# A hybrid attention and gMLP trunk on 8 cores: paired stick-breaking scores, other fillers at the layer boundaries, and index weights fetched ahead of x

### What does this kernel compute?

```python
proj = a @ w_in_even[i]
qa, ka, va, qi, ki, wi, qb, kb, vb = jnp.split(proj, split_points, axis=-1)
...
z = jnp.einsum('bqhd,bshd->bhqs', qb, k).astype(jnp.float32) * (HEAD_DIM ** -0.5)
log_fail = jnp.where(strict, jax.nn.log_sigmoid(-z), 0.0)
after = lax.cumsum(log_fail, axis=3, reverse=True) - log_fail
a = jnp.where(strict, jnp.exp(jax.nn.log_sigmoid(z) + after), 0.0)
return jnp.einsum('bhqs,bshd->bqhd', a.astype(v.dtype), v)
```

### Which lines change?

`z` takes a pair of heads: it waits until both heads of the pair before are subtracted, and issues its four matmuls with the two halves of the array in turn. PE runs both halves of `turn` that stood around the second z behind it. `keep_warm` becomes three runs of fillers of 8, 8 and 4 bf16 matmuls of 512 columns, with a wait for `y_squared` and one for the first `hg_done` between them, in place of 14 f32 matmuls of 128 columns. SP issues `w_idx[k]` ahead of `xT[k]`.

```diff
-WARM = 14
+FILL = (8, 8, 4)
...
+                    sp.dma_start(self.w_idx[:, k, :], io["w_idx"][:, k, :]).then_inc(self.idx_landed[k], 16)
                     sp.dma_start(self.xT[:, k, :], io["xT"][k]).then_inc(self.x_landed[k], 16)
-                    sp.dma_start(self.w_idx[:, k, :], io["w_idx"][:, k, :]).then_inc(self.idx_landed[k], 16)
...
-                def z(h):
-                    m, e = h // 2, h % 2
+                def z(m):
                     pe.wait_ge(q["kb_copied"], 2 * m + 2)
-                    if h == 0:
+                    if m:
+                        pe.wait_ge(q["sub_done"], 2 * m)
+                    else:
                         pe.wait_ge(q["va_copied"], NT)
-                        pe.wait_ge(q["q_copied"], 1)
-                    elif h == 1:
+                        pe.wait_ge(q["v_copied"], NT)
                         pe.wait_ge(q["q_copied"], 2)
-                        pe.wait_ge(q["v_copied"], NT)
-                    else:
-                        pe.wait_ge(q["sub_done"], h - 1)
-                    rows = slice(HD * e, HD * (e + 1))
                     for c in range(2):
-                        ins = pe.matmul(self.ps[:, 2 + 2 * e + c, :], self.qb[rows, m, :],
-                                        self.kb[rows, m, c * HALF:(c + 1) * HALF], start=True, stop=True)
-                    ins.then_inc(q["z_ready"], 1)
+                        for e in range(2):
+                            rows = slice(HD * e, HD * (e + 1))
+                            ins = pe.matmul(self.ps[:, 2 + 2 * e + c, :], self.qb[rows, m, :],
+                                            self.kb[rows, m, c * HALF:(c + 1) * HALF], start=True, stop=True)
+                            if c:
+                                ins.then_inc(q["z_ready"], 1)
...
-                    z(2 * m)
+                    z(m)
                     if m:
                         turn(2 * m - 2, 1)
-                    z(2 * m + 1)
-                    if m:
                         turn(2 * m - 1, 0)
                         pv(2 * m - 2)
...
-                def keep_warm():
-                    for _ in range(WARM):
-                        pe.matmul(self.ps[:, 1, 0:P], self.ones[:, :], self.ident[:, :], start=True, stop=True)
+                def filler(n):
+                    moving = self.vis[:, 0:HALF // 2].bitcast(BF16)
+                    for _ in range(n):
+                        pe.matmul(self.ps[:, 1, :], self.ident_bf[:, :], moving, start=True, stop=True)
+
+                def keep_warm(b):
+                    filler(FILL[0])
+                    pe.wait_ge(q["y_squared"], 2 * b + 2)
+                    filler(FILL[1])
+                    pe.wait_ge(q["hg_done"], QUARTERS * b + 1)
+                    filler(FILL[2])
```

More of the change, by code:

```diff
@@ L959, in _ @@
                          lambda i: turn_feat(0, 3) if i == 2 else None)
-                keep_warm()
+                keep_warm(0)
                 out_rows(1, G_D0, NFB, ff_chunk(0), ffn(0, G_F0, 1))
-                keep_warm()
+                keep_warm(1)
                 def turn_uv(j):
@@ L994, in _ @@
                 out_rows(2, G_GO, 8, uv_chunk, lambda i: turn_uv(i + 1) if i in (1, 2) else None)
-                keep_warm()
+                keep_warm(2)
                 out_rows(3, G_D1, NFB, ff_chunk(1), ffn(1, G_F1, 3))
```

### Where does the old version spend its time?

How to read it: one execution, slowest core, us unless ns; L and a number is a source line. 1 busy time by engine, 2 the same in 40 slices (tenths; PEclk the granted TensorE clock), 3 DMA queues, 4 the chain that set the end, 5 groups by cost and what they waited for, 6 DMA issues and landing times.

```text
span 524.7 us, 7365 instructions; the slowest of 8 cores (520.9 to 524.7 us)
## 1 busy us (share of the span) xinstructions
PE 467.8 (89%) x2904; PEld 243.6 (46%) x2904; DVE 438.2 (84%) x495; ACT 334.9 (64%) x357; POOL 134.5 (26%) x93
## 2 busy tenths in 40 slices
PE   2999999997999699977899998798977999899995
PEld 1555556743454466543344433443443454444442
DVE  3947999879878999786779887897999987999993
ACT  5854653464364589856457666767756696878951
POOL 4910894743033087017000000120005012000000
PEclk9999999999799889999899999898998999999998
DMA  7968862020220226895999999988989999999941
GB/s 220 332 190 249 280 234 82 2 91 0 81 81 0 81 81 207 285 299 182 255 333 290 334 343 347 345 288 279 295 290 322 345 343 352 317 334 342 346 184 40
DMA packets 19633, 122.00 MB, mean 233 GB/s; under 512 B 2448, under 2 KB 3600, under 8 KB 6160
## 3 DMA queue, kind: packets, MB, share of 16 engines
q1 hardware_dynamic: 19456, 121.54, 69.7%
q10 hardware_dynamic: 144, 0.00, 0.0%
HBM read 120.88 MB, written 0.52 MB: 231 GB/s over the span
## 4 chain that ended last, share of the span: by engine, by line
PE 50%; DVE 25%; ACT 9%; DMA 8%; issue 4%; POOL 3%; POOLq 0%; SPq 0%; ACTq 0%; DVEq 0%
DVE w_lo L301 14%; PE ps L334 7%; PE ps L335 7%; PE ps L336 7%; DMA w_stage<-weights 6%; ACT w_hi L295 4%; PE ps L596 3%; PE ps L789 2%; PE ps L762 2%; DVE cum L1378 2%; PE ps L341 2%; PE ps L343 2%; PE ps L342 2%; PE ps L660 2%; PE ps L658 2%
## 5 line engine op out<-in xcount | busy, mean ns | idle before, releaser
L301 DVE TENSOR_TENSOR w_lo<-w_stage,w_hi 128x2048 bf16<-128x2048 f32 (+1 forms) x91 | 210.1, 2346 | 21.3 <-ACT w_hi L295 21.2
L295 ACT ACTIVATE w_hi<-w_stage 128x2048 bf16<-128x2048 f32 (+1 forms) x101 | 187.6, 1890 | 20.4 <-DMA w_stage<-weights 20.3
L334 PE MATMUL ps<-w_hi,featT 128*128 128x512 bf16 x256 | 98.7, 386 | 7.9 <-ACT featT L1139 3.3
L335 PE MATMUL ps<-w_lo,featT 128*128 128x512 bf16 x256 | 99.1, 387 | 0.0
L336 PE MATMUL ps<-w_hi,featT 128*128 128x512 bf16 x256 | 98.8, 386 | 0.0
L301 POOL TENSOR_TENSOR w_lo<-w_stage,w_hi 128x2048 bf16<-128x2048 f32 x12 | 49.1, 4090 | 18.4 <-ACT w_hi L295 18.1
L550 POOL TENSOR_SCALAR small<-small 128x1 f32<-128x1 f32 x4 | 4.7, 1170 | 190.2 <-ACT junk L1176 190.2
L334 PEld LDWEIGHTS ps<-w_hi,featT 128*128 128x128 bf16 x256 | 25.4, 99 | 38.4 <-ACT featT L1139 4.2
L1318 DVE TENSOR_SCALAR_CACHE_REDUCE junk<-score,small 128x1024 bf16<-128x1024 f32 x31 | 39.6, 1278 | 1.0
L336 PEld LDWEIGHTS ps<-w_hi,featT 128*128 128x128 bf16 x256 | 25.5, 99 | 31.2 <-issue 1.8
L335 PEld LDWEIGHTS ps<-w_lo,featT 128*128 128x128 bf16 x256 | 25.3, 99 | 27.6 <-issue 1.8
(11 more groups left out here) (208 smaller groups left out, 893.8 us busy)
## 6 DMA issues: line engine op xcount, KB each, us to landing
w_stage<-weights SPq DMA_DIRECT2D x102, 1024.0 KB, 10.4
xT<-xT SPq DMA_DIRECT2D x8, 512.0 KB, 10.3
gain<-gains SPq DMA_DIRECT2D x7, 512.0 KB, 10.3
w_idx<-w_idx SPq DMA_DIRECT2D x8, 194.0 KB, 10.0
sw<-spatial_w SPq DMA_DIRECT2D x1, 1024.0 KB, 10.5
v_gain<-v_rows SPq DMA_DIRECT2D x1, 1024.0 KB, 12.0
v_bias<-v_rows SPq DMA_DIRECT2D x1, 1024.0 KB, 14.0
vis<-hidden SPq DMA_DIRECT2D x1, 512.0 KB, 20.5
```

The costliest lines, as they stand in the source:

```text
L295: eng.activation(hi, src, ACT.Copy).then_inc(self.hi_done, 1)
L301: eng.tensor_tensor(self.w_lo[SLOT_OF[g]][:, a:b], self.stage[STAGE_OF[g]][:, a:b], self.w_hi[SLOT_OF[g]][:, a:b], ALU.subtract).then_inc( ...
L334: pe.matmul(out, x_hi, hi, start=first, stop=False)
L335: pe.matmul(out, x_hi, lo, start=False, stop=False)
```

### How long did it take before?

| | us |
|---|---|
| median of 3 runs (525.76 to 526.32) | 526.07 |
| the profiled execution | 526.44 |
| span of its slowest core, core 3 | 524.7 |
| spans of the other cores | 520.9 to 523.9 |
| PE busy on core 3 | 467.8 (89%) |
| DVE busy | 438.2 (84%) |
| ACT busy | 334.9 (64%) |
| POOL busy | 134.5 (26%) |

### What was predicted before the run?

The chain that ended last was read as half PE, a quarter DVE, with the bound moving. Terms -1.7 (start), -0.25 (pairs), 0, -0.8, +0.65 (boundaries) sum to -2.1 us, a 523.9 us median; range 522.0 to 526.0.

### Did it help?

Faster: a run takes 0.73% less time than it did.

| | before | after |
|---|---|---|
| median, 4 runs each on one chip | 526.20 us | 522.13 us |
| lowest to highest | 525.76 to 526.54 | 521.63 to 522.79 |
| ratio after/before, 95% interval | | 0.9927, 0.9911 to 0.9943 |
| spans of the cores in the profiled execution | 520.9 to 524.7 | 516.5 to 520.5 |

The kernel became 4.1 us faster, where 2.1 were forecast. 522.13 lies just inside the range (522.0 to 526.0). Timed again on two other chips the same kernel gained less: 0.9970 (0.9955 to 0.9986) and 0.9966 (0.9949 to 0.9983), that is 1.6 and 1.8 us. Both the extra and the difference between the chips ask for a cause. (Some executions had the cores of a die at a lower clock; they are left out of every ratio and mean.)

The account below looks back on a forecast made before the run.

Parts of the forecast that it names:

- Start, -1.7: At the start, w_idx ahead of x lets POOL start at 6.26 and PE at 8.3 instead of 10.02: 1.7 us.
- the other slices do not take it back: In the start's stage, later slices keep the 1.7 us gain, since PE and not the transfers set its length.
- Pairs, -0.25: Scoring heads in pairs at m = 1 to 3: -1.25, +0.5 and +0.5 for the clock, together -0.25 us.
- the fall of 0.5: Clock falling behind PE's larger hole at m = 2: +0.8 us where it happens, six in ten, taken as +0.5.
- Boundary 0, 0: At boundary 0 the new fillers fill a 1.21 us hole without delaying the transposes: 0 us.
- Boundary 1, -0.8: At boundary 1 fillers keep the clock up (four in five) and ACT gets its 0.92 us wait back: -0.8 us.
- Boundary 2, +0.65: At boundary 2 twenty fillers outlast the wait, transposes start 0.68 us late: +0.65 us.
- B: Rival: at m = 2 the clock falls as long as at m = 1; sum +1.6, 527.7 us; chance 0.08.
- the mark of being wrong: Prediction called wrong if PE's half-rate time between 125 and 190 grows by more than 7 us.
- C: Rival: pairs cost more than they bring, clock falls 3.4 us at m = 2 and 3; sum -0.75, 525.3; chance 0.2.
- A: Rival: the start gives 0 to 0.4 us because gT or x[0] lands later; 525.3 to 525.7; chance 0.15.
- D: Rival: PE's clock rises sooner at the start, no fall at m = 2; sum -3.55, 522.5; chance 0.17.

Follow-up runs that it names:

- a1: The kernel after, unedited, timed again on a second chip: 0.9970 (0.9955 to 0.9986) of before, 1.6 us.
- a2: The kernel after, unedited, timed again on a third chip: 0.9966 (0.9949 to 0.9983) of before, 1.8 us.
- 1st: The first profile of the unedited kernel after, from the comparison with a median of 522.13 us, ratio 0.9927.
- e1: Before with only the transfer order changed, each slice's w_idx issued ahead of its x: 0.9987 (0.9976 to 0.9997), 0.7 us below before.
- e4: The kernel after with 16 fillers in place of 20 at boundary 2: 0.9959 (0.9944 to 0.9974), 2.2 us below before.
- e7: The kernel after with 16 fillers at boundary 2 and 8 bf16 fillers in the pairs' holes: 0.9923 (0.9900 to 0.9945), 4.1 us below before.
- e8: The kernel after with VectorE's wi copy moved ahead of the split of the last x: 0.9930 (0.9892 to 0.9968) of before.
- e3: Before with only the new fillers, at all three boundaries: 0.9983 (0.9973 to 0.9992), 0.9 us below before.
- e5: Before with the new fillers at boundary 1 alone: 0.9975 (0.9963 to 0.9987), 1.3 us below before.
- e2: Before with only the heads scored in pairs (z and the new order of turn): 0.9979 (0.9967 to 0.9991), 1.1 us below before.

### Why was the prediction right, and where it was not?

Its sign and its range stood; its sum was 2 us short on the first chip. The mean span of the first profile is 3.7 us below that of before (518.8 for 522.5), by stages: start -1.5, heads -0.7, softmax to boundary 1 -0.4, behind boundary 1 -1.7, boundary 2 +0.7, the rest -0.1. On the two other chips the time was near the forecast (1.6 and 1.8), and that is luck in part: by their profiles the start gave nothing where 1.7 was taken, and boundary 1 gave 2.0 where 0.8 was taken. The terms one by one:

- **Start, -1.7.** The first profile gives -1.5 at z of m = 1. The mechanism was half right: `gT` does decide POOL's start, but it came at 3.68, not 6.26, and `xT[0]` became PE's gate. What failed is the step "the other slices do not take it back": it looked at the transfers and POOL and not at DVE, whose `wi` copy stands behind the last two splits. PE's wait there (0.4 to 1.8 us) and the fall behind it took back up to all. In a1 and a2 the start was worth nothing at z of m = 1. The six profiles with the new order and the copy in its old place (1st, a1, a2, e1, e4, e7) have z of m = 1 at 124.8 in the mean, the four with the old order at 125.6: 0.8 us, as e1's time said; with the copy moved ahead (e8) it was 123.5, 2.1 us. The forecast also let the range widen for a clock at 1.2 GHz at the start, read from four records in 3.75 us; the granted clock between 9 and 14 us is 1.00 on core 3 before, so the profile's own row does not show that clock. I had read the stage as PE's alone, because in the kernel before PE was late enough to wait for nobody. The estimate from the fixed cost of the Trainium skill (DMA: Bandwidth & Descriptors, Anatomy of one DMA) had `w_idx[0]` land well before 6.26 and `gT` as the gate; the trace agrees on the gate (POOL was released by `gT` at 3.68).
- **Pairs, -0.25.** m = 1 brought more (means of the four profiles with single heads, before, e1, e3 and e5, 22.7 us; of the four with pairs, 1st, a1, a2 and e2, 21.0): -1.7, where -1.25 was taken. m = 2 lost 0.9 (20.05 to 20.97), where 0.75 was taken, 0.25 and the fall of 0.5. m = 3 cost nothing, where 0.25 was taken. Together -0.8. The undersized term is m = 1, and the second table shows what it lacked: the time at 1.2 GHz. At the same 10.2 us of it, as on core 3, the pairs won 0.9, under the 1.25 of the forecast. On 22 of 32 cores the clock was back after 3.4 us, which was not in the term and gave the rest. At m = 2 the total is near and its parts are not. Cores without a fall took no more time than before, where +0.25 was taken. But 24 of 32 had a fall, for 3.4 or 6.8 us, and took 1.5 or 2.5 us more than those without, where 0.8 was taken for a fall. The Trainium skill (TensorEngine Tiling (Array Packing), PSUM Bottleneck) says that the copy out of PSUM may become the bottleneck behind a faster TensorE. The trace agrees for m = 2 and 3, where nothing was won and PE waits 1.6 to 3.6 us for DVE, which stands behind ACT's copy; at m = 1 PE waits there as well (1.6 to 3.1 us), and yet time was won.
- **Boundary 0, 0.** Right: 3.0 and 1.5 us from the fillers to `hg` and on to the transposes, before and after.
- **Boundary 1, -0.8.** Right in kind, too small: the stretch behind it is 1.7 us shorter in the first profile, 2.0 in a1 and a2, 1.3 in e5. It was priced by core 3's 0.92 us of waiting. But core 3 had the mildest case: from the first to the last copy of `featT` it took 5.1 us, the mean of the cores was 5.6, and after it is 4.0 on every core: 1.1 us for core 3, 1.6 in the mean.
- **Boundary 2, +0.65.** Right: 0.68 on core 3, 0.7 in the mean, and e4 takes it back.
- **Rivals.** B did not come (its terms add up to +1.5, not +1.6): the falls at m = 2 last 3.4 or 6.8 us, under its 8.5; at m = 3 they last up to 13.7 us, but PE waits for DVE there and the last stretch took 18.2 us on such cores and 17.7 to 17.9 on the others. Time at 1.2 GHz between 125 and 190 us went from 18.2 to 20.8 us per core, 2.6 more, under the 7 that I had named as the mark of being wrong. C's falls came at m = 2 and at m = 3, but not its price, since m = 1 brought more and m = 3 cost nothing. For the start, A is close to what the other two chips did, by a different mechanism: not `gT` or x[0] late, but DVE late at the stage's end. D's number was the nearest on the first chip, but the falls at m = 2, which it left out, were there.

The stretches of the heads by the time at 1.2 GHz in them (mean us, in brackets how many of 32 cores; single heads: before, e1, e3, e5; pairs: 1st, a1, a2, e2):

| at 1.2 GHz | m = 1 to 2, single | m = 1 to 2, pairs | m = 2 to 3, single | m = 2 to 3, pairs |
|---|---|---|---|---|
| none | | | 19.8 (21) | 19.4 (8) |
| 3.4 us | 20.5 (1) | 20.7 (22) | 20.6 (11) | 20.9 (10) |
| 6.8 us | 21.4 (1) | 21.8 (1) | | 21.9 (14) |
| 10.2 us | 22.6 (25) | 21.7 (9) | | |
| 13.7 us | 24.2 (5) | | | |

With pairs, the eight cores without a fall at m = 2 are ones that had had 6.8 or 10.2 us of it at m = 1; the table shows what went together, not what caused the shorter stretches.

Open is a spread of up to 1.9 us between profiles from the softmax to boundary 1 (148.4 to 150.3 in the table), where ACT waits 12 to 16 us for weights on every core of before, a1 and e8. e8 took 1.1 us more there than a2 and 1.5 more than before. Its ACT waited longer for weights between 225 and 330 us, 14.6 us in the mean of the cores against 13.2 (before) and 13.4 (a1), which goes with the loss; what delays the transfers was not tried. Open is also why the clock fell at 30 us on one core in the first profile and on six and three in the others, and so whether the gain of 4.1 us belongs to the first chip or to the moment.

### What carries over to other kernels?

When a stage starts earlier, look at its end for the engine that now comes second: a 0.15 us copy behind 2.5 us of work that nobody waited for before took back up to all that the reordered transfers gave. Price a change on all cores, not on the slowest one alone: the slowest was the mildest case at the boundary that mattered most. And cheap matmuls in a hole pay where the clock would fall behind it, and cost what they last beyond the wait: four of them 0.68 us at boundary 2, five of them 1.1 us on cores that had not waited at 29 us.

### What did the runs show of the hardware?

- A transfer of 4 KB in its own queue landed later when the other queue began with 512 KB than when it began with 194 KB: on core 3 at 6.26 and 3.68, in the mean of the cores at 5.4 to 5.6 in four profiles and at 4.1 to 4.6 in ten.
- The length of a hole alone did not decide whether the clock fell behind it. In the kernel after, core 0 had 2.54 us at m = 2 and stayed at 2.4 GHz; in a1, core 3 had 0.61 us at 29 and fell to 1.2, and in a2 the same core had 0.64 us at 31 and did not. PE's row with the hole and the clock's window, first of core 0, then of a1's core 3:

```profile
152.09 0.63 PE L790 MATMUL ps<-ident,cum 128*128 128x128 f32 x4 [2.54 <-DVE aT L1393]
```

```profile
152.80:156.20 3.40, 3.40 (x36) 1.82 (x33) 3.40 (x3) 2.53 (x3) 0.29 (x1) 1.00 0.03 7
```

```profile
29.95 0.39 PE L615 MATMUL ps<-w_hi,xa 128*128 128x512 bf16 x1 [0.61 <-DVE small L1288]
```

```profile
32.40:35.00 2.60, 2.60 (x6) 1.02 (x5) 0.00 (x0) 1.02 (x2) 0.63 (x2) 0.50 0.91 307
```

- Some stages repeat closely over chips and kernels: from boundary 2's transposes to the end it is 100.2 to 100.4 us in the mean of the cores, in all fourteen profiles. Others do not (softmax to boundary 1, above). In a stage of the first kind the mean over cores shows a change such as the 0.68 us of boundary 2, where the time of the slowest core has an interval of 0.5 us or more to either side.
